# Norms in a two-block transformer kernel: factors made per token, first products in four banks

### What is the reference?

```python
# first block, layers i = 0, 1 (sliding-window, then forgetting attention)
    mix = jnp.concatenate([self_out, cross_out], axis=-1) @ w_out[i]
    x = layer_norm(DN_ALPHA * x + mix, ln_attn_g[i], ln_attn_b[i])
    ffn = swiglu(...)          # i = 1: moe_swiglu over 8 experts
    x = layer_norm(DN_ALPHA * x + ffn, ln_ffn_g[i], ln_ffn_b[i])

def rms_norm(x, g):
    xf = x.astype(jnp.float32)
    y = xf * lax.rsqrt(jnp.mean(xf * xf, axis=-1, keepdims=True) + EPS)
    return (y * g.astype(jnp.float32)).astype(x.dtype)

# second block, layers l = 0, 1, on h = meta tokens and x
    n = rms_norm(h, norm_mix[l])
    h = h + hybrid_mixer(n, ...)      # projections of n, two attentions, gates, y @ w_out
    n = rms_norm(h, norm_ffn[l])
    h = h + conv_gated_mlp(n, w_up[l], conv_ffn[l], w_down[l])
```

### Which lines change?

Four things are altered in each norm and behind it. The sums of squares are made with the squares as the stationary operand, 128 tokens at a time, and one column of 1/1024 as the moving one, so that a sum stands in its token's partition. Root and reciprocal are made on 2 or 3 columns; VectorE lays the factors on diagonals, and a product with a matrix of ones spreads them over all partitions, in PSUM. The sums of the mean of three layer norms, and the squares of three RMS norms with their sums, are moved in among the products before them. The first products after a norm take the tiles outside and four banks (three in the mixer) inside, and wait for the high part and for the rest of a tile apart; so does the product of y at the end of the mixer.

```diff
-        sd = TM[:, 5, :]
+        root3 = sm[:, 488:491]
+        spread_diag = TM[:, 5, :]
+        stat_tiles = [(0, 128), (128, 256), (T2 - 128, T2)]
...
+            def four_products(keys, x, t0, t1, steps, name, ends, high, low):
+
+                (ca, ha, la), (cb, hb, lb) = take(KT, 256), take(KT, 256)
+                banks = [PB.take(pe, name(key), ends(key)) for key in keys]
+                for k in range(KT):
+                    pe.wait_ge(*high(k))
+                    for i, bank in enumerate(banks):
+                        h, l, c_ = (ha, hb)[i // 2], (la, lb)[i // 2], slice(128 * (i % 2), 128 * (i % 2) + 128)
+                        mm(bank[:, 0:t1 - t0], h[:, k, c_], x[0][:, k, t0:t1], k == 0, False)
+                        mm(bank[:, 0:t1 - t0], l[:, k, c_], x[0][:, k, t0:t1], False, False)
+                    pe.wait_ge(*low(k))
+                    for i, bank in enumerate(banks):
+                        h, c_ = (ha, hb)[i // 2], slice(128 * (i % 2), 128 * (i % 2) + 128)
+                        ins = mm(bank[:, 0:t1 - t0], h[:, k, c_], x[1][:, k, t0:t1], False, k == KT - 1)
+                        if k == KT - 1:
+                            if i % 2:
+                                c = (ca, cb)[i // 2]
+                                ins.then_inc(*w_used.up(c))
+                                steps.same(name(keys[i]), w_used.at(c))
+                            else:
+                                ins.then_inc(*steps.up(name(keys[i])))
+
...
-            def mix_out(layer):
+            def mix_out(layer, stats):
                 for c in range(4):
-                    run(product([2 * c, 2 * c + 1], m_, NM, T2, mixo.pe, lambda key: ("mix out", layer, key),
-                                lambda key: (mixo.dve, ("res", layer, key)),
-                                (lambda k: mixo.dve.at(("low", layer))) if c == 0 else None))
-
-            def layer_norm(li, res):
-                bank = PB.take(pe, ("mu", li), (ln.dve, ("centered", li, 7)))
+                    strand = product([2 * c, 2 * c + 1], m_, NM, T2, mixo.pe, lambda key: ("mix out", layer, key),
+                                     lambda key: (mixo.dve, ("res", layer, key)),
+                                     (lambda k: mixo.dve.at(("low", layer))) if c == 0 else None)
+                    for i in range(2):
+                        next(strand)
+                        next(strand)
+                        if 2 * c + i >= 3:
+                            next(stats)
+                    run(strand)
+                run(stats)
+
+            def means(li, res):
+
+                bank = PB.take(pe, ("mu", li), (ln.dve, ("centered", li, 7)), keep=True)
                 for k in range(KT):
                     pe.wait_ge(*res(k))
                     ins = mm(bank[:, 0:S], C("mean"), r3[:, k, NM:T2], k == 0, k == KT - 1)
-                ins.then_inc(*ln.pe.up(("mu", li)))
+                    if k == KT - 1:
+                        ins.then_inc(*ln.pe.up(("mu", li)))
+                    yield
+                PB.give(("mu", li))
+
+            def column_stats(bank, k, spans):
+
+                for i, (t0, t1) in enumerate(spans):
+                    ins = mm(bank[:, i:i + 1], q3[:, k, t0:t1], C("mean", 0, 1), k == 0 and i == 0,
+                             k == KT - 1 and i == len(spans) - 1, skip_group_check=True)
+                return ins
+
+            def spread_roots(bank, n):
+
+                for c in range(0, n, 128):
+                    ins = mm(bank[:, c:min(c + 128, n)], C("ones"), spread_diag[:, c:min(c + 128, n)], c == 0,
+                             c + 128 >= n, skip_group_check=True)
+                return ins
+
+            def layer_norm(li):
                 bank = PB.take(pe, ("var", li), (ln.act, ("sd", li)))
                 for k in range(KT):
                     pe.wait_ge(*ln.act.at(("square", li, k)))
-                    ins = mm(bank[:, 0:S], C("mean"), q3[:, k, NM:T2], k == 0, k == KT - 1)
+                    ins = column_stats(bank, k, [A_, B_])
                 ins.then_inc(*ln.pe.up(("var", li)))
-
...
+            def first_unit(f, steps, bk, x_high, x_low, t0, t1):
+
+                n = t1 - t0
+                for z in range(2):
+                    c, h, l = take(4, 512)
+                    for k in range(4):
+                        kk = 4 * z + k
+                        pe.wait_ge(*x_high(kk))
+                        for i, bank in enumerate(bk):
+                            c_ = slice(128 * i, 128 * i + 128)
+                            mm(bank[:, 0:n], h[:, k, c_], nH[:, kk, t0:t1], kk == 0, False)
+                            mm(bank[:, 0:n], l[:, k, c_], nH[:, kk, t0:t1], False, False)
+                        pe.wait_ge(*x_low(kk))
+                        for i, bank in enumerate(bk):
+                            ins = mm(bank[:, 0:n], h[:, k, 128 * i:128 * i + 128], nL[:, kk, t0:t1], False, kk == KT - 1)
+                            if k == 3 and i == 3:
+                                ins.then_inc(*w_used.up(c))
+                                steps.pe.same(("in", f, 0, 3), w_used.at(c))
+                            elif kk == KT - 1:
+                                ins.then_inc(*steps.pe.up(("in", f, 0, i)))
+
+            def ffn_out(f, t0, t1, evacuated, stats):
                 n = t1 - t0
                 for g in range(KT):
                     bank = PB.take(pe, ("ffn out", f, g), evacuated(g))
...
             def fox_projections():
-                for c in range(6):
+                four_products([0, 1, 2, 3], n_, NM, T2, fox.pe, lambda key: ("fox", key),
+                              lambda key: (fox.act, ("raw", key)), lambda k: ln.act.at(("high", 1, k)),
+                              lambda k: ln.dve.at(("low", 1, k)))
+                for c in range(2, 6):
                     run(product([2 * c, 2 * c + 1], n_, NM, T2, fox.pe, lambda key: ("fox", key),
-                                lambda key: (fox.act, ("raw", key)),
-                                (lambda k: ln.dve.at(("low", 1, k))) if c == 0 else None))
...
-            def rms_norm(ri, h_ready):
-                bank = PB.take(pe, ("ms", ri), (rms.act, ("sd", ri)))
+            def mean_squares(ri):
+
+                bank = PB.take(pe, ("ms", ri), (rms.act, ("sd", ri)), keep=True)
                 for k in range(KT):
                     pe.wait_ge(*rms.act.at(("square", ri, k)))
-                    ins = mm(bank[:, 0:T2], C("mean"), q3[:, k, :], k == 0, k == KT - 1)
-                ins.then_inc(*rms.pe.up(("ms", ri)))
+                    ins = column_stats(bank, k, stat_tiles)
+                    if k == KT - 1:
+                        ins.then_inc(*rms.pe.up(("ms", ri)))
+                    yield
+                PB.give(("ms", ri))
+
+            def rms_norm(ri):
+                bank = PB.take(pe, ("rms", ri), (rms.dve, ("scaled", ri, 7)))
+                pe.wait_ge(*rms.dve.at(("diag", ri)))
+                spread_roots(bank, T2).then_inc(*rms.pe.up(("rms", ri)))
 
             def mixer(L):
                 done = set()
...
+                c, h, l = take(KT, 256)
+                banks = [PB.take(pe, ("bv", L, i), (pj.dve, ("bv", L, i))) for i in range(3)]
                 for k in range(KT):
+                    pe.wait_ge(*rms.act.at(("high", 2 * L, k)))
+                    for bank, (t0, t1) in zip(banks, tiles):
+                        mm(bank[0:t1 - t0, 0:256], nH[:, k, t0:t1], h[:, k, :], k == 0, False)
+                        mm(bank[0:t1 - t0, 0:256], nH[:, k, t0:t1], l[:, k, :], False, False)
                     pe.wait_ge(*rms.dve.at(("low", 2 * L, k)))
-                rows(256, n_, tiles, pj.pe, lambda i: ("bv", L, i), lambda i: (pj.dve, ("bv", L, i)))
+                    for i, (bank, (t0, t1)) in enumerate(zip(banks, tiles)):
+                        ins = mm(bank[0:t1 - t0, 0:256], nL[:, k, t0:t1], h[:, k, :], False, k == KT - 1)
+                        if k == KT - 1:
+                            if i == 2:
+                                ins.then_inc(*w_used.up(c))
+                                pj.pe.same(("bv", L, i), w_used.at(c))
+                            else:
+                                ins.then_inc(*pj.pe.up(("bv", L, i)))
 
                 def projections():
                     def pair(c, what, steps):
...
-                    run(product([2 * c, 2 * c + 1], y_, 0, T2, tail.pe, lambda key: ("mixed", L, key),
-                                lambda key: (tail.dve, ("h", L, key)),
-                                (lambda k: tail.dve.at(("y low", L, k))) if c == 0 else None))
+                four_products([0, 1, 2, 3], y_, 0, T2, tail.pe, lambda key: ("mixed", L, key),
+                              lambda key: (tail.dve, ("h", L, key)), lambda k: tail.act.at(("y high", L, k)),
+                              lambda k: tail.dve.at(("y low", L, k)))
+                stats = mean_squares(2 * L + 1)
```

(137 more changed lines are left out.)

### What does the profiler show before the change?

One profiled execution on the slowest core, in us unless ns is written; L12 is line 12 of the kernel. 1 busy time (PEld: TensorE's weight loads), 2 busy tenths in 40 slices (PEclk: granted clock), 3 DMA queues, 4 the chain that ended last, 5 costly groups with the idle time before them and its releaser, 6 DMA issues.

```text
span 2622.8 us, 35504 instructions
## 1 busy us (share of the span) xinstructions
PE 2398.1 (91%) x15008; PEld 2132.6 (81%) x15008; DVE 1776.6 (68%) x2425; ACT 1315.6 (50%) x1620; POOL 40.6 (2%) x50
## 2 busy tenths in 40 slices
PE   6989999868999999999996898799999898799999
PEld 6679989567888888888885887688999787688999
DVE  5755553747888898898896547655774557656773
ACT  4554443426777776776775433244443433243442
POOL 0000000000000000000000001000000001000000
PEclk9989999878999999999998888799999889799999
DMA  7225444026999999999994221034545221043544
GB/s 249 81 85 189 164 158 146 1 81 234 360 340 340 364 340 335 366 344 331 364 345 171 97 90 40 1 129 136 176 158 191 90 88 49 1 129 129 177 152 138
DMA packets 162373, 482.16 MB, mean 184 GB/s; under 512 B 8992, under 2 KB 102304, under 8 KB 130976
## 3 DMA queue, kind: packets, MB, share of 16 engines
q1 hardware_dynamic: 162208, 479.83, 51.8%
HBM read 478.75 MB, written 1.05 MB: 183 GB/s over the span
## 4 chain that ended last, share of the span: by engine, by line
PE 81%; DVE 11%; ACT 5%; issue 1%; SPq 1%; DMA 0%; DVEq 0%; ACTq 0%
PE pb L455 79%; ACT wH L1213 2%; PE pb L463 2%; DVE ringL L1759 2%; DVE W L1768 1%; DVE rX L1768 1%; DVE TM L1774 1%; DVE sq L1759 1%; ACT L1210 1%; DVE W L1759 0%; DVE W L2489 0%; DVE rX L1762 0%; DVE nL L1759 0%; DVE sm L1895 0%; ACT W L1210 0%
## 5 line engine op out<-in xcount | busy, mean ns | idle before, releaser
L1759 DVE TENSOR_TENSOR ringL<-ring,wH 128x2048 fp32r<-128x2048 f32 (+1 forms) x467 | 1036.7, 2222 | 458.3 <-ACT wH L1213 457.9
L1213 ACT ACTIVATE wH<-ring 128x2048 fp32r<-128x2048 f32 (+1 forms) x467 | 866.4, 1857 | 509.0 <-PE pb L455 483.0
L455 PE MATMUL pb<-nH,wH 128*128 128x272 f32 (+1 forms) x2056 | 617.2, 300 | 34.9 <-DVE nL L1759 34.9
L455 PE MATMUL pb<-nL,wH 128*128 128x272 f32 (+1 forms) x2056 | 602.4, 293 | 0.0
L455 PE MATMUL pb<-nH,ringL 128*128 128x272 f32 (+1 forms) x2056 | 602.2, 293 | 0.0
L455 PEld LDWEIGHTS pb<-nH,wH 128*128 128x128 f32 x2056 | 403.1, 196 | 46.3 <-issue 43.4
L455 PEld LDWEIGHTS pb<-nL,wH 128*128 128x128 f32 x2056 | 403.1, 196 | 1.1
L455 PEld LDWEIGHTS pb<-nH,ringL 128*128 128x128 f32 x2056 | 403.4, 196 | 0.0
L455 PE MATMUL pb<-wH,xgH 128*128 128x512 f32 x704 | 284.6, 404 | 4.8 <-DVE ringL L1759 4.8
L455 PE MATMUL pb<-wH,xgL 128*128 128x512 f32 x704 | 280.6, 399 | 0.0
L455 PE MATMUL pb<-ringL,xgH 128*128 128x512 f32 x704 | 278.2, 395 | 0.0
(11 more groups left out here) (241 smaller groups left out, 3311.3 us busy)
## 6 DMA issues: line engine op xcount, KB each, us to landing
ring<-w_exp_in SPq DMA_DIRECT2D x176, 1024.0 KB, 4.9
ring<-w_exp_out SPq DMA_DIRECT2D x88, 1024.0 KB, 5.0
ring<-w_up SPq DMA_DIRECT2D x44, 1024.0 KB, 4.8
ring<-w_in SPq DMA_DIRECT2D x28, 1024.0 KB, 5.1
ring<-w_ffn_in SPq DMA_DIRECT2D x22, 1024.0 KB, 4.8
ring<-w_down SPq DMA_DIRECT2D x32, 704.0 KB, 4.0
ring<-w_out SPq DMA_DIRECT2D x16, 1024.0 KB, 5.4
ring<-w_gate SPq DMA_DIRECT2D x16, 1024.0 KB, 5.4
```

What stands on the lines that cost most here:

```text
L455: return pe.e.matmul(out, lhsT, rhs, start=start, stop=stop, **kw)
L1213: return act.e.activation(out, x, ACT.Copy, **kw)
L1759: return dve.e.tensor_tensor(out, x, y, op)
```

### How fast was the old version?

| | |
|---|---|
| Time, median of 3 (lowest to highest) | 2624.61 us (2621.23 to 2634.22) |
| Profiled execution, own time / span | 2624.92 us / 2622.8 us |
| Mean granted TensorE clock | 0.937 |
| TensorE matmul busy | 2398.1 us, 91% |
| VectorE busy | 1776.6 us, 68% |
| ScalarE busy | 1315.6 us, 50% |
| Chain that ended last | PE 81%, DVE 11%, ACT 5% |

### What was predicted before the run?

The tensor engine was taken to set the end, standing still around eight norms while others make the factors. Factor path -6.5, early starts -17 and column sums +9 gave -14.5, so 2610 us, 2597 to 2622 in 8 of 10 cases.

### What happened to the run time?

Run time stayed within half a per cent, up by 0.38%.

The changed kernel took 2634.06 us (median of 20 runs, 2622.81 to 2644.84) against 2624.74 us before (20 runs, 2619.09 to 2634.22): a ratio of 1.0038, with a 95% interval of 1.0027 to 1.0050. It became slower, by 0.38% or about 10 us.

What follows compares the result with a forecast made beforehand.

Steps and rivals of the forecast that it cites:

- early starts: First products after norms start at the first high part, not the first rest: -17 us together, up to -4 before each mixer.
- a shorter factor path: In each of eight norms, square root and reciprocal on 2 or 3 columns, plus diagonal and spreading product: -0.8, together -6.5 us.
- the column sums: One-column sums of squares in the norms: 4.8 us against 3.9 per RMS norm, 3.2 against 3.7 per layer norm; +9 us.
- the clock at which the column sums run: Passes of few columns in the norms' sums estimated at 0.1 us each at full clock, from 0.20 at clock 0.50.
- the router products: Measured basis for pricing a product of few columns: 12 took 2.40 us at clock 0.50, 0.20 each.
- the strongest way to the other side: Column sums at half clock in every norm, 3 to 4 us more each, mixer's start swallowed: 2630 us; no separate chance given.
- the mixer's start: First products after the two norms before a mixer start early: -4 us each, swallowed by conversions in the adverse course.
- The move among the products: Sums moved among earlier products: last RMS sum waits behind residual and square, +2 in three, +3 in the first.

### Why was the prediction wrong?

The forecast was 2610 us (2597 to 2622), 14.5 us faster; it came out about 10 us slower, at 2634.06 us. It added three terms, and all three came out worse: early starts -17 us (measured about -6), a shorter factor path -6.5 us (about -1), and the column sums +9 us (about +16). The early starts were missed by most, some 11 us; without the column sums, though, the kernel would have become faster.

**The main cause of the slowdown: the column sums of the squares.** Two kernels that differ only in these sums, both with the new starts, the new factor path and every sum behind the products, took 2633.9 us with columns and 2617.0 us with wide sums: 15.7 us by their ratios to the kernel before (1.0034 and 0.9974). In their traces the sums of the eight norms took 49.4 us with columns and 32.4 us wide, so the 17 us stand in the sums themselves. (The kernel with wide sums reads its roots from the wrong columns, so its values are not right; one with wide sums, the old factor path and right values took 2619.3 us, the same within the noise.) Summing with the squares as weights and one moving column has a weight load for each 128 tokens, and in the traces the granted clock fell from 2.4 to 1.2 GHz during such sums in all four layer norms.

**The step that failed: the clock at which the column sums run.** The forecast took 0.20 us a pass at half clock from the router products, and halved it for the sums, which it took to run at full clock. The prices were right: 0.217 us at half clock, 0.113 at full (48 passes in 5.41 us). The assumption on the clock was not. In the first layer norm of the changed kernel the granted clock went from 1.00 to 0.50 in the midst of the sums, with TensorE shown busy throughout, and 32 passes took 5.52 us, not 3.2; with wide sums it stayed at 1.00 and they took 3.72. In the kernel with columns behind the products the sums of the four layer norms took 4.6, 5.0, 4.1 and 6.1 us, those of the last RMS norm 8.2 where the wide ones took 3.8, and those of the first RMS norm 10.4 us where the wide ones took 5.9. In the changed kernel the clock was at half for part or all of the sums in five of eight norms; the three whose sums stand among the products kept it in the profiled run. The Trainium skill, on its page "TensorE: Matmul & The Clock Gate", Part 1, says that the default state of the clock is throttled and that activity releases it; the rows agree as far as the wide sums go, under which the clock rose again in the first RMS norm (0.50, then 0.82), and show besides that it did not rise in 10.4 us of one-column passes. The same page's section "LDWEIGHTS (loading the stationary operand)" gives P / 1.2 ns for P columns, 107 ns for 128 as an estimate; that agrees with the 113 ns a pass at full clock, and not with the 217 ns at half.

The forecast had named this course, sums at half clock throughout, as the strongest way to the other side, and put it at 2630 us. Its own figures, 3 to 4 us more in each of eight norms, come to 2634 to 2642 us before anything is taken off for the mixer's start. It gave the course no chance of its own; a result within 0.5% of the time before, as this one of 0.4%, had 0.43.

**The factor path (forecast -6.5 us).** Smaller root and reciprocal, paid for by a diagonal and a product, were to save 0.8 us in each norm (by the forecast's own parts, 2.0 less 0.4 and 0.6, it would be 1.0). With wide sums the way from the end of the sums to the scaling shrank by 0.58 us in the first layer norm (2.34 to 1.76) and by 0.33 us in the second RMS norm (2.44 to 2.11); with the clock lost to the column sums it shrank by 0.06 in that layer norm. Over the whole kernel the path was worth about 1 us (ratio 0.9974 against 0.9978, well inside the noise). The way over TensorE and back was undersized.

**The early starts (forecast -17 us).** Alone they took 2619.3 us, a ratio of 0.9978, about -6 us. The mechanism was right where the next work was ready: the second layer norm with its projections went from 82.4 to 78.3 us, and the third RMS norm with the mixer's first product from 19.6 to 15.6. It brought next to nothing in two other places. Ahead of the first mixer the product waited 10.92 us, where it had been 11.01, in the end for the rest of its own weight chunk, which comes after the norm on VectorE; the forecast had 4 us there. Ahead of the first feed-forward of the second block eight products ran early, then TensorE waited 1.44 us for the first rest; 5.5 us at half clock followed, as they had before. From the end of that norm's sums to the start of the next norm's it took 206.7 us, before 206.6, where the forecast had -1.8; why the early products gained nothing there stays open.

**The move among the products (forecast as part of the +9).** With wide sums it cost about 3.5 us (2619.3 to 2622.9 us, intervals overlapping), with columns nothing measurable (2633.9 to 2634.1). The forecast thought of a wait for the last square; the real one is for the first. TensorE stood 2.45 us inside the product of y, since ScalarE had two weight conversions and a table load of 1.28 us before the squares, and its clock went to half after that. The branch products, y and the second RMS norm together took 60.4 us before, 59.8 with the new starts and factors and wide sums, 62.1 with columns behind the products, and 65.7 with columns among them.

**What stays open.** Executions of the changed kernel differ by up to 23 us, with mean clocks of 0.926 to 0.938. Part of it is a stretch of mixer projections that runs at half clock in some traces and not in others, before the change too. Whether the change makes it likelier was not settled. Nor was it shown what in a one-column pass lets the clock fall.

### What carries over to other kernels?

Price a change of TensorE's work at the clock which that work will be granted, not at the one its predecessor had. At full clock 32 passes of one column (0.113 us each) take as long as the 16 wide ones that they replace (3.72 us), so nothing is saved, and here they did not hold the clock. Where sums or first products are moved ahead, walk the queue of the engine that feeds them (table loads, conversions) and the last operand of each product, weights included: a start that is early by one operand still waits for the last. Shortening a step on another engine by adding a round trip through TensorE saves only the difference, here 0.3 to 0.6 us of 2.3 to 2.4.

### What did the runs show of the hardware that was not expected?

- The granted clock fell from 1.00 to 0.50 while TensorE was shown fully busy with one-column passes (5.52 us for 32), and stayed at 0.50 through 10.4 us of them. A long product right ahead did not settle it: in one trace 48 such passes behind a product at full clock ran at 1.00 throughout (5.41 us) in the second RMS norm, and fell to half in the midst (8.24 us) in the fourth.
- A one-column fp32 pass with 128x128 weights took 0.113 us at 2.4 GHz and 0.217 us at 1.2 GHz, so its time scales with the granted clock.
- One kernel's time scatters with its mean granted clock: 0.938 went with 2622.8 us and 0.926 with 2646.0 us of the same program.
